# Four modulation chunks moved out of the RWKV readout, two into the gates stage and the next layer's four into the routing; the gates stage's norm and blend rearranged

## The diff under test

Three blocks are edited. The gates stage makes eight chunks (4 to 11) and no longer six; its sync engine issues the load of chunk k ahead of the store of chunk k - 2, where it was the store of k - 1 that had to be out before the next load. In it the head norms are summed to one column per token and head (24 columns), rooted and inverted there, and spread back over the 64 channels by 24 small matmuls against the identity; before, sums, root and reciprocal were done on 1,536 columns. TensorE's first chunk product now waits for the whole norm (normed), where it waited for the root. The blend 1 + (a - 1) k_a is made by ScalarE between the sigmoids, where VectorE made it after them. The readout makes no chunk. The routing of layer 0 makes layer 1's chunks 0 to 3: two loads between the first and second four of the experts' weight loads, two loads after the rows are stored; their matmuls stand between the transposes of the affinities and those of the chosen lists.

```diff
@@ -934,18 +934,23 @@
     rT, kT, wl, al, gl = fm[:, 0:2, :], fm[:, 2:4, :], fm[:, 4, :], fm[:, 5, :], fm[:, 6, :]
     with ExitStack() as stack:
         a = Scope(nc, stack)
-        tmp, tmp2 = a.sb("rg_tmp", [P, 2, T]), a.sb("rg_tmp2", [P, 2, T])
+        tmp = a.sb("rg_tmp", [P, 2, T])
         restart = a.sb("rg_restart", [P, T])
         cols, wu, au = a.sb("rg_cols", [P, N_COL]), a.sb("rg_wu", [P, B_W]), a.sb("rg_au", [P, B_W])
         z = a.ps("rg_z", [P, 4, 512])
         ns = a.ps("rg_ns", [P, 2, 2, 512])
         bon = z[:, 0, 0:NT * B_HEADS].rearrange("p (t h) -> p t h", h=B_HEADS)
+        sums = ns[:, 1, 1, HALF:HALF + NT * B_HEADS]
+        inv = a.sb("rg_inv", [P, NT * B_HEADS])
+        rest = a.sb("rg_rest", [P, 2])
+        rested, blended = g.sem("rg_rested"), g.sem("rg_blended")
+        inverted, spread_out, normed = g.sem("rg_inverted"), g.sem("rg_spread"), g.sem("rg_normed")
         loaded, acted, looked, gated = g.sem("rg_loaded"), g.sem("rg_acted"), g.sem("rg_looked"), g.sem("rg_gated")
         squared, summed, rooted, chain = g.sem("rg_squared"), g.sem("rg_summed"), g.sem("rg_rooted"), g.sem("rg_chain")
         bonus_in, bonus_out = g.sem("rg_bonus_in"), g.sem("rg_bonus_out")
         scanned, excluded = g.sem("rg_scanned"), g.sem("rg_excluded")
-        NORM_AT = 4
-        MOD_AT, MOD_N = (8, 12), 6
+        NORM_AT, SPREAD_AT = 4, 8
+        MOD_AT, MOD_N = (8, 12), 8
         slots = r.pmh[:, 0:2 * KD * MOD_W].rearrange("p (s k n) -> p s k n", s=2, k=KD)
         part = r.pmh[:, 2 * KD * MOD_W:2 * KD * MOD_W + 2 * MOD_W].rearrange("p (s n) -> p s n", s=2)
         m = Modulation(g, a, "rm", list(range(4, 4 + MOD_N)), [slots[:, n, :, :] for n in range(2)], part,
@@ -959,23 +964,31 @@
                 sync.dma_start(au[:, :], at(g.a_up, layer)).then_inc(loaded, 16)
                 for k in range(MOD_N):
                     m.load(sync, k, layer)
+                    if k >= 2:
+                        m.store(sync, k - 2)
                     m.load_rows(sync, k, layer)
-                    if k >= 1:
-                        m.store(sync, k - 1)
-                m.store(sync, MOD_N - 1)
+                for k in range(MOD_N - 2, MOD_N):
+                    m.store(sync, k)
                 m.wait_stored(sync, MOD_N)
 
             @block.scalar
             def _(act):
                 act.activation(wl, wl, ACT.Tanh).then_inc(acted, 1)
                 act.activation(gl, gl, ACT.Sigmoid).then_inc(acted, 1)
+
+                def blend(n, db):
+
+                    act.wait_ge(gated, n)
+                    act.wait_ge(rested, 1)
+                    act.activation(r.kd[:, db, :], r.b[:, db, :], ACT.Identity, bias=rest[:, db % 2:db % 2 + 1],
+                                   scale=cols[:, C_KA + db % 2:C_KA + db % 2 + 1]).then_inc(blended, 1)
+
                 act.wait_ge(loaded, 48)
 
                 for n in range(16):
                     if n == NORM_AT:
                         act.wait_ge(summed, 1)
-                        act.activation(tmp2[:, :, :].rearrange("p b (h n) -> p b h n", h=2), ns[:, :, :, 0:HALF],
-                                       ACT.Sqrt).then_inc(rooted, 1)
+                        act.activation(inv[:, :], sums, ACT.Sqrt).then_inc(rooted, 1)
                     d, blk, half = (n % 8) // 4, (n % 4) // 2, n % 2
                     dst, col = (r.xc, C_W0) if n < 8 else (r.b, C_A0)
                     act.wait_ge(looked, n + 1)
@@ -983,6 +996,9 @@
                                    bias=cols[:, col + 2 * d + blk:col + 2 * d + blk + 1]).then_inc(gated, 1)
                     if n + 1 == MOD_AT[1]:
                         m.keep(act, 0)
+                    if n >= 10 and n % 2 == 0:
+                        blend(n, (n - 10) // 2)
+                blend(16, 3)
                 m.evict(act, 0)
                 for k in range(1, MOD_N):
                     m.keep(act, k)
@@ -995,13 +1011,24 @@
                 for n in range(16):
                     if n == NORM_AT:
                         pe.wait_ge(squared, 1)
-                        for blk in range(2):
-                            for half in range(2):
-                                mm = pe.matmul(ns[:, blk, half, 0:HALF], g.cst[:, O_HB:O_HB + P],
-                                               tmp[:, blk, half * HALF:(half + 1) * HALF], start=True, stop=True)
+                        for t in range(NT):
+                            for blk in range(2):
+                                c = t * B_HEADS + 2 * blk
+                                mm = pe.matmul(sums[:, c:c + 2], tmp[:, blk, t * P:(t + 1) * P], g.cst[:, O_HS:O_HS + 2],
+                                               start=True, stop=True)
                         mm.then_inc(summed, 1)
+                    if n == SPREAD_AT:
+
+                        pe.wait_ge(inverted, 1)
+                        for t in range(NT):
+                            for blk in range(2):
+                                for h in range(2):
+                                    c = t * B_HEADS + 2 * blk + h
+                                    mm = pe.matmul(ns[h * HD:h * HD + HD, blk, t // 3, t % 3 * P:t % 3 * P + P],
+                                                   inv[:, c:c + 1].to_broadcast([P, HD]), g.ident, start=True, stop=True)
+                        mm.then_inc(spread_out, 1)
                     if n == MOD_AT[0]:
-                        pe.wait_ge(rooted, 1)
+                        pe.wait_ge(normed, 1)
                         m.multiply(pe, 0)
                     if n == MOD_AT[1]:
                         m.join(pe, 0)
@@ -1033,25 +1060,24 @@
 
                 link(dve.memset(restart[:, :], 1.0))
                 link(dve.memset(restart[:, 0:T:CH], 0.0))
+                dve.tensor_scalar(rest[:, :], cols[:, C_KA:C_KA + 2], -1.0, 1.0, ALU.mult, ALU.add).then_inc(rested, 1)
 
                 dve.wait_ge(rooted, 1)
-                link(dve.tensor_scalar(tmp2[:, :, :], tmp2[:, :, :], 1e-12, None, ALU.max))
-                link(dve.reciprocal(tmp2[:, :, :], tmp2[:, :, :]))
-                link(dve.scalar_tensor_tensor(r.nkk[:, :, :], r.nkk[:, :, :], -1.0, tmp2[:, :, :], ALU.mult, ALU.mult))
+                link(dve.tensor_scalar(inv[:, :], inv[:, :], 1e-12, None, ALU.max))
+                dve.reciprocal(inv[:, :], inv[:, :]).then_inc(inverted, 1)
+                dve.wait_ge(spread_out, 1)
+                nkk4 = r.nkk[:, :, :].rearrange("p b (h n) -> p b h n", h=2)
+                dve.scalar_tensor_tensor(nkk4, nkk4, -1.0, ns[:, :, :, 0:HALF], ALU.mult, ALU.mult).then_inc(normed, 1)
+                dve.wait_ge(normed, 1)
                 dve.wait_ge(gated, 8)
                 for db in range(4):
                     way = slice(None) if db < 2 else slice(None, None, -1)
                     dve.tensor_tensor_scan(r.cs[:, db, way], restart[:, :], r.xc[:, db, way], 0.0, ALU.mult,
                                            ALU.add).then_inc(scanned, 1)
 
-                dve.wait_ge(gated, 16)
-                for db in range(4):
-                    blk = db % 2
-                    link(dve.tensor_scalar(r.kd[:, db, :], r.b[:, db, :], 1.0, cols[:, C_KA + blk:C_KA + blk + 1],
-                                           ALU.subtract, ALU.mult))
                 for d in range(2):
-                    link(dve.scalar_tensor_tensor(r.kd[:, 2 * d:2 * d + 2, :], r.kd[:, 2 * d:2 * d + 2, :], 1.0, kT,
-                                                  ALU.add, ALU.mult))
+                    dve.wait_ge(blended, 2 * d + 2)
+                    link(dve.tensor_tensor(r.kd[:, 2 * d:2 * d + 2, :], r.kd[:, 2 * d:2 * d + 2, :], kT, ALU.mult))
 
                 link(dve.tensor_tensor(tmp[:, :, :], r.kd[:, 0:2, :], r.kd[:, 2:4, :], ALU.add))
                 for blk in range(2):
@@ -1484,15 +1510,6 @@
         yps = a.ps("ro_yps", [P, 2, 2, 512])
         gps = a.ps("ro_gps", [P, 2, 512])
         tps = gps
-        mps = a.ps("ro_mps", [P, MOD_W])
-        MOD_HERE, MOD_NEXT = 2, 4
-        assert DEPTH == 2
-        following = DEPTH - 1
-        w = [g.fm[:, 0:6, :].rearrange("p a b -> p (a b)")[:, 0:KD * MOD_W].rearrange("p (k n) -> p k n", k=KD),
-             a.sb("ro_mod_w", [P, KD, MOD_W])[:, :, :]]
-        m = Modulation(g, a, "rn", [10, 11, 0, 1, 2, 3], w,
-                       g.fm[:, 7:11, :].rearrange("p a b -> p (a b)")[:, 0:2 * MOD_W].rearrange("p (s n) -> p s n", s=2),
-                       [mps[:, :]], [sps[0:2, :, :].rearrange("p a b -> p (a b)")])
         loaded, zeroed, moved, stepped = g.sem("ro_loaded"), g.sem("ro_zeroed"), g.sem("ro_moved"), g.sem("ro_stepped")
         read, added, gated, gate_kept = g.sem("ro_read"), g.sem("ro_added"), g.sem("ro_gated"), g.sem("ro_gate_kept")
         chain, var, root, done = g.sem("ro_chain"), g.sem("ro_var"), g.sem("ro_root"), g.sem("ro_done")
@@ -1508,23 +1525,8 @@
                 sync.dma_start(ln[:, :, :].rearrange("p a n -> p (a n)"),
```

(69 more changed lines are left out.)

## The program it belongs to

```python
for i in range(DEPTH):
    m_l = jnp.split((s_l @ w_mod[i] + b_mod[i])[:, None, :], 6, axis=-1)   # w_mod[i]: 1024 x 6144
    m_c = jnp.split(s_c @ w_mod[i] + b_mod[i], 6, axis=-1)
    ...  # attention, RWKV-7, neighbourhood attention
# in the RWKV part (the gates stage)
kk = heads(k * k_k)
kk = kk / jnp.maximum(jnp.sqrt(jnp.sum(kk * kk, axis=-1, keepdims=True)), 1e-12)
w = -jax.nn.softplus(-(w0[d] + jnp.tanh(wl) @ w_up[d])) - 0.5
a = jax.nn.sigmoid(a0[d] + al @ a_up[d])
kd = k * (1 + (a - 1) * k_a)
# readout: y summed over both directions, normed per head, plus bonus, times g
# routing: softmax(h @ w_router), top_k per expert, then the experts
```

## Baseline

| block | begins in layer 0 | next block begins | begins in layer 1 | next block begins |
|---|---|---|---|---|
| gates | 484.62 | 561.75 | - | - |
| readout | 731.97 | 802.64 | 2222.9 | 2277.51 |
| routing | 897.34 | 959.45 | 2342 (window) | 2404 (window) |

### Profiler output for the unedited kernel

How to read it: one execution, slowest core, us unless ns; L and a number is a source line. 1 busy time by engine, 2 the same in 40 slices (tenths; PEclk the granted TensorE clock), 3 DMA queues, 4 the chain that set the end, 5 groups by cost and what they waited for, 6 DMA issues and landing times. The chain is left out here.

```text
span 3027.1 us, 55348 instructions
## 1 busy us (share of the span) xinstructions
PE 2472.5 (82%) x23076; PEld 1918.0 (63%) x23076; DVE 1912.4 (63%) x2233; ACT 1347.9 (45%) x1540; POOL 582.3 (19%) x442
## 2 busy tenths in 40 slices
PE   2998877688665999999926997857966599999993
PEld 0997653486354777777716995626845567777772
DVE  1343666564434999899933336765643589998994
ACT  2212544232222767777723115533313267777772
POOL 2111002443231121111022010025421201111102
PEclk7998997799785999999968999978987599999996
DMA  7210003103525999999934100040032599999993
GB/s 265 73 49 25 1 1 109 65 4 115 201 87 220 359 385 379 382 382 381 367 114 154 61 8 25 1 172 3 4 133 110 227 346 383 387 379 379 387 375 122
DMA packets 132612, 576.75 MB, mean 191 GB/s; under 512 B 12528, under 2 KB 35824, under 8 KB 82944
## 3 DMA queue, kind: packets, MB, share of 16 engines
q1 hardware_dynamic: 125232, 548.50, 47.2%
q0 software_dynamic: 7168, 25.17, 3.5%
HBM read 537.88 MB, written 38.90 MB: 191 GB/s over the span
## 5 line engine op out<-in xcount | busy, mean ns | idle before, releaser
L2178 ACT ACTIVATE ff_w_hi<-ff_w_raw 128x2048 fp32r<-128x2048 f32 x376 | 720.1, 1918 | 308.2 <-PE ex_gp L2102 128.5
L2225 DVE TENSOR_TENSOR ff_w_lo<-ff_w_raw,ff_w_hi 128x2048 fp32r<-128x2048 f32 x376 | 835.5, 2285 | 14.8 <-ACT ff_w_hi L2178 14.8
L2247 POOL DMA_INDIRECT summed<-ex_ye,ex_sent x32 | 90.7, 2835 | 917.5 <-issue 683.7
L2096 PE MATMUL ex_up<-ff_w_hi,ex_xe_hi 128*96 128x512 f32 x512 | 203.8, 398 | 5.9 <-ACT ff_w_hi L2178 5.9
L2096 PE MATMUL ex_gp<-ff_w_hi,ex_xe_hi 128*96 128x512 f32 x512 | 205.3, 401 | 3.3 <-DVE ex_xe_lo L2280 3.3
L2096 PE MATMUL ex_yp<-ff_w_hi,ex_hidT_hi 128*96 128x512 f32 x512 | 203.2, 397 | 3.7 <-DVE ex_hidT_lo L2280 3.7
L2097 PE MATMUL ex_gp<-ff_w_hi,ex_xe_lo 128*96 128x512 f32 x512 | 203.1, 397 | 0.0
L2097 PE MATMUL ex_yp<-ff_w_hi,ex_hidT_lo 128*96 128x512 f32 x512 | 203.0, 397 | 0.0
L2097 PE MATMUL ex_up<-ff_w_hi,ex_xe_lo 128*96 128x512 f32 x512 | 201.6, 394 | 0.0
L620 PE MATMUL pj_ps<-pj_w_hi,pj_hT_hi 128*128 128x256 f32 (+1 forms) x576 | 163.7, 284 | 3.4 <-DVE pj_w_lo L545 3.4
L620 PE MATMUL pj_ps<-pj_w_hi,pj_hT_lo 128*128 128x256 f32 (+1 forms) x576 | 162.5, 282 | 0.0
(11 more groups left out here) (336 smaller groups left out, 5578.0 us busy)
## 6 DMA issues: line engine op xcount, KB each, us to landing
ff_w_raw<-w_e_gate SPq DMA_DIRECT2D x128, 1024.0 KB, 6.9
ff_w_raw<-w_e_up SPq DMA_DIRECT2D x128, 1024.0 KB, 10.1
ff_w_raw<-w_e_down SPq DMA_DIRECT2D x128, 1024.0 KB, 8.6
rk_pmh<-w_mod SPq DMA_DIRECT2D x12, 2048.0 KB
pj_w<-w_in SPq DMA_DIRECT2D x20, 1024.0 KB, 5.3
mod_w<-w_mod SPq DMA_DIRECT2D x4, 2048.0 KB, 16.2
fm<-w_mod SPq DMA_DIRECT2D x4, 2048.0 KB, 9.6
ro_mod_w<-w_mod SPq DMA_DIRECT2D x4, 2048.0 KB, 11.3
```

Of the source, the lines that this page charges most:

```text
L2096: pe.matmul(out[:, half, :], hi(2 * q + i), w_hi[:, i, cols], start=(q == 0 and i == 0), stop=False)
L2178: act.activation(f.w_hi[:, n % HI_SLOTS, :, :], f.w_raw[:, n % RAW_SLOTS, :, :], ACT.Copy).then_inc(s.hi, 1)
L2225: eng.tensor_tensor(f.w_lo[:, n % HI_SLOTS, :, :], f.w_raw[:, n % RAW_SLOTS, :, :], f.w_hi[:, n % HI_SLOTS, :, :].bitcast(F32), ALU.subtra ...
L2247: pool.indirect_dma_start(g.summed[:, :], bass.IndirectOffsetOnAxis(sent[:, u:u + 1], 0), ye[:, u, :], None, compute_op=ALU.add).then_inc( ...
```

## A guess before measuring

The prediction took the chain of modulation chunks, not VectorE, to set what the change touches. Gates +18, readouts -29, layer 0's routing +11 and layer 1's +1 sum to +1 us, no change: 3027 us, range 3009 to 3046.

## On the chip

New time over old: 1.0045, so close to no change.

The changed kernel takes 3041.69 us (median of five runs; 3035.8 to 3042.55) against 3026.66 for the kernel before: ratio 1.0045, 95% interval 1.0032 to 1.0059, some 13.6 us slower. Loaded anew, in a second comparison, it came to 1.0034 (1.0020 to 1.0048). Its profiled execution took 3039.91 us.

What follows compares the result with a forecast made beforehand.

Steps and rivals of the forecast that it cites:

- likeliest case: Whole kernel: no change, within 0.3% of the kernel before, at 3027 us; chance 0.42.
- the case that had 0.30: Whole kernel: the changed kernel is slower than the kernel before; chance 0.30.
- three large terms of the sum: Both layers' gates +18 us, both readouts together -29, layer 0's routing +11.
- +9 us for each gates stage: Gates, each layer: first row eviction moves to about 520, the block ends near 571; +9 us each, +18 in all.
- The strongest way to slower: Gates, both layers: spread and first products at half clock throughout, everything behind 9 us later still, 3045 us; slower had 0.30.
- The two more chunks: Gates, each layer: the eighth chunk's weights land at 560, 10 us after the sixth's; counted within the +9.
- VectorE isn't the limit in the gates: Gates: the chain of modulation chunks sets the time; smaller reciprocal and blend on ScalarE are worth little by themselves.
- the readout, -23 and -6 forecast: Readout: six VectorE tiles take 14.9 us, not 21.0; layer 0's block ends 23 us earlier, layer 1 gains 6.
- the routing, +11 forecast: Routing, layer 0: another 4 MB keeps DMA busy to 947, block ends near 971, +11 us; layer 1 under 1.

## Afterwards

### Why the time was inside the range and its likeliest case was not

The forecast was 3027 us with a range of 3009 to 3046 and no change as the likeliest case. The kernel is 0.45% slower (3041.69 us, ratio 1.0045, interval 1.0032 to 1.0059): inside the range, but in the case that had 0.30. Of the three large terms of the sum one, the gates stage, was mis-sized; the range was wide enough to hide it.

**Main cause.** In the gates stage the rearranged norm and blend hold up the first modulation chunk, and every later chunk hangs on it through the order of stores and loads. The first product moved from 16.5 to 26.7 us into the block, the first row eviction from 28.4 to 41.7, and the eighth load went at 74.4. With only the norm and blend put back, eight chunks kept, these stood at 16.0, 27.9 and 60.7; the two gates blocks took 79.0 and 81.4 us in place of 92.1 and 91.3 (means of two profiles), 23 us together, and the whole kernel came to 1.0007 of the one before (0.9988 to 1.0026). That is 8 to 11 us by the ratios and not 23; in that profile the RWKV chunks block, which nobody edited, was 10 us longer than before over both layers. A second pair of kernels shows the same cause: with four chunks in the routing, six in each gates stage and two in each readout, the kernel with the new norm, blend and order of loads took 1.0048 of the one before and the one with the old 1.0001, some 14 us, of which the gates blocks show 13.1. Norm and blend were always changed together, so how the cost divides between them is read from rows and not from a run.

**The step that failed: +9 us for each gates stage.** The mechanism was right: the forecast said that the norm ahead of the first product and the blends ahead of the first eviction would delay the chunks. Its size was wrong: the blocks grew by 15.4 and 15.3 us, +31 in all against +18. The eviction was put at about 520 on the old trace's scale; it came at 484.6 + 41.7 = 526.3. The fourth load was put at 525 and went at 533.4; of these 8.4 us the block's end kept 4.5 in the first profile (575.5 for 571) and 6.9 in the second. The 10.2 us ahead of the first product are nearly all in three pieces of the timeline: the second four lookups, 5.48 us in place of 2.85; the 24 matmuls that spread the norm, 5.39 us; and VectorE's 1.75 us multiply with its hand-over, which TensorE now waits for. The blends in ScalarE's line made most of the rest: from the last four lookups to the eviction 5.7 us, where it had been 3.4. The forecast had the third load, which goes right behind the first product, at about 508; it came at 484.6 + 28.8 = 513.4, so 5 of the 6 us by which the eviction was later than forecast were lost there, in matmuls at the lower clock and in the number of small ones. The twelve sum matmuls with two output columns took 5.28 us, as long as the four with 384 columns before, and the clock was still at 1.2 GHz behind them: 0.52 granted over the first 24.9 us, 0.69 over 16.5 before; with norm and blend put back the second four lookups took 2.84 us at 1.00. The strongest way to slower had named this (the spread and the first products at half clock, both gates stages 9 us later still, 3045 us). Its condition came true for the sums, the lookups and most of the spread, not for the first product (1.93 us, 1.92 before); the stages came 6 us later still, and its 3045 us was nearer than the forecast. The Trainium skill's page "TensorE: Matmul & The Clock Gate", section "What's actually happening", says that the default state is throttled and activity releases the throttle. The traces agree in kind, and differ in when: the clock rose some 10 us behind TensorE's first lookup in the kernel before (487.78; granted 0.55 over 493.12 to 498.62, then 1.00) and some 21 us behind it in the changed one (481.88; 0.53 over 497.96 to 503.46, then 1.00), though TensorE was at work nearly all that time in both.

**The two more chunks: about as dear in the one block as in the other.** The forecast counted them as the gates stage's cost against a gain in the readout. With chunks 10 and 11 made in the readout again and all else as in the changed kernel, gates lost 11.5 and 8.2 us and the readouts gained 6.9 and 8.8: a move from one chain to another, some 4 us dearer by blocks and no different by the two kernels' ratios (1.0048 with them in the readout). The two costs of the gates stage feed each other: two more chunks there cost 19.7 us over both layers with the new norm and 9.8 with the old (160.4 against 150.6 us, the orders of loads differing), and the new norm 23 us with eight chunks and 13.1 with six.

**Right: VectorE isn't the limit in the gates.** Its 9.75 us reciprocal on 1,536 columns became 0.30 us on 24, and its first scan starts at 505.14, 26.7 us into the block, where it had been at 28.0. The last VectorE work other than the bonus copy ended at 541.2, and the block at 569.4. The saved time became idle time: 26 us ahead of the bonus copy, where it had been 12.5.

**Right: the readout, -23 and -6 forecast, -24.4 and -8.1 measured.** VectorE's pace of 2.48 us a tile, seen before only in the last three, held for all six without chunks between: 14.9 us, as forecast. Layer 1 gained 2 us more than that pace gives.

**Right: the routing, +11 forecast, +10.8 measured.** DMA was busy to about 943 in the changed profile, the third and fourth chunks' weights came at 56.0 and 61.3 us into the block (forecast 55.7 and 60.7), the fourth's when the lists were ready; these, there at 943.4, were turned at 948.1 behind its product.

**The sum.** +30.7 - 32.5 + 11.2 = +9.4 us by blocks; the two comparisons give +13.6 and +10.3. What is left is of the size by which blocks whose code nobody edited move between loadings.

### What to carry to other kernels

When work is laid into another chain's waits, look for the first instruction of the guest that feeds a store or a load, and keep host work from moving ahead of it; here 13.8 us at the first row eviction were still 13.1 and 9.9 us at the block's end. Making a non-limiting engine's operation small is worth nothing if it puts its result ahead of the limiting chain. And price small matmuls by their number, at the lower clock: here twelve narrow ones took as long as four wide ones, and the clock rose later for what followed.

### What the runs showed of the hardware that was not expected

Twelve fp32 matmuls (24 records) with two moving columns took 5.28 us at 1.2 GHz, 0.22 us a record, while the same number of the same form at the end of the stage took 2.84 at the higher clock; loading the 128 x 128 weights took 5.19 us of the 5.28 (PEld), so the two moving columns were not what cost.

VectorE operations were held up by GpSimd's work. In the changed kernel's gates stage, VectorE (merged row of two) beside GpSimd (merged row of four):

```profile
528.65 12.59 DVE L1088 SCALAR_TENSOR_TENSOR rk_b<-rk_b,rk_nkk 128x1536 f32<-128x1536 f32 x2
```

```profile
529.81 7.07 POOL L1100 TENSOR_TENSOR rk_xc<-fm,rk_xc 128x768 f32<-128x768 f32 x4
```

The same two operations took 3.54 us before, when GpSimd was idle. The first of them took 9.85 us (up to 9.86 in three other profiles) for 1.76 alone and ended 1.6 us after the last of the four GpSimd operations, so it was kept through all four, not through one. GpSimd's 2 x 512 folds took 1.75 to 2.77 us beside a busy VectorE and 1.25 to 1.26 alone. In the kernel before, an operation with one tensor input met the same: the first of VectorE's four blends (tensor_scalar, 128x768), beside the same four GpSimd operations, took 8.61 us, and the other three 2 us together. The Trainium skill's "GPSIMD Engine Reference", section "1. Specifications", says that its SBUF interfaces are shared with VectorE, with contention for VectorE instructions in a 2-port mode or with two SBUF inputs; the trace agrees for the second kind, and the blend may be of the first, which no run here shows. It cost the changed kernel nothing, since VectorE had 26 us to spare.

The RWKV chunks block, 5,064 matmul records and no edit in any kernel, took 169.5 to 178.0 us over eight profiles. Two profiles each of two of the kernels lay within 169.5 to 173.4, and so did the one profile with the fourth load ahead of the first store (170.6 and 171.3). The three kernels with the old norm, with six chunks and with the routing move alone had 173.8 to 178.0. Kernel before and routing move alone (stretch, its length, busy time of PE, PEld, DVE, ACT and POOL, granted clock, DMA share, GB/s):

```profile
561.75:731.97 170.22, 145.04 (x5064) 132.81 (x5064) 97.84 (x196) 55.79 (x121) 68.42 (x84) 0.95 0.02 4
```

```profile
558.90:734.40 175.50, 146.68 (x5064) 133.37 (x5064) 98.01 (x196) 55.66 (x121) 68.42 (x84) 0.95 0.02 4
```

Busy times and clock are nearly the same; the profile puts 9.2 us of TensorE's idle time down to issue in the slower one and 5.7 in the faster. With this block counted in, the blocks of each kernel add up to within 6 us of what its ratio gives (without it, the old norm and the routing move alone are 13 to 15 us off), but why it differs (the placing of the program, or chance in a single profile) stays open: no run here was made for it. It is not the only such stretch: the program up to layer 0's gates stage, unedited too, took 476.2 to 488.3 us over the eight profiles, 484.6 and 483.8 in the kernel before and 478.5 and 476.2 in the changed one. A difference of a few microseconds between two profiles can't be laid to a change before a second profile has shown it.
